# Shared-expert output matmuls moved to the first five steps of an expert loop, with one weight load and one transposition moved as well

### Which function is being tuned?

```python
scores = jax.nn.sigmoid(x @ router_w)                 # 64 experts, top 8 of 4 groups of 8
...
hb = jax.nn.silu(jnp.einsum('nd,edf->nef', xb, ex_w1)) * jnp.einsum('nd,edf->nef', xb, ex_w3)
routed = jnp.einsum('nef,efd->nd', hb * gb[..., None], ex_w2)
shared = jnp.einsum('nf,fd->nd', jax.nn.silu(x @ sh_w1) * (x @ sh_w3), sh_w2)
return routed + shared
```

### Which lines change?

1. The table `SECOND` goes. `second_groups(j)` puts group 0 in step 0 and groups 2j-1 and 2j in steps 1 to 4.
2. In a step of TensorE the groups stand behind mm1(j) and the pick, ahead of mm2(j-1) and of the transpositions of h(j). The wait for `sw2` moves from `second` to step 0, at that same place.
3. SP loads `w_pj` at the middle of the loop (it waits for mm1 of the first 23 steps), ahead of the second `half_pass`, not behind it.
4. VectorE does `turned_rows(64, 0)` ahead of `first_index(2)`.

The groups' matmuls, banks and additions are the same.

```diff
-    SECOND = {4 * n + 4: (n,) for n in range(NY)}
-    assert [n for j in sorted(SECOND) for n in SECOND[j]] == list(range(NY))
...
+        def second_groups(j):
+
+            if j > NP_:
+                return []
+            return [2 * j - 1, 2 * j] if j else [0]
...
-            half_pass(more * STEPS + HS, lambda p: HP + p, HP)
-            sp.wait_ge(s_mm1, more * STEPS + (max(SECOND) + 1))
+            sp.wait_ge(s_mm1, more * STEPS + HS)
             for n in range(2):
                 sp.dma_start(w_pj[:, :, n], w_ple_proj[0, :, 512 * n:512 * n + 512].rearrange("(c p) n -> p c n", p=P)
                              ).then_inc(s_pj, 16)
+            half_pass(more * STEPS + HS, lambda p: HP + p, HP)
...
             dve.tensor_tensor(hh, hu, hs, ALU.mult).then_inc(s_hsh, 1)
+            turned_rows(64, 0)
             first_index(2)
-            turned_rows(64, 0)
...
-                    for n in SECOND.get(j, ()):
+                    for n in second_groups(j):
                         add_second(ys, n)
...
                     if n >= 3:
                         pe.wait_ge(s_yd, ys + (n - 2))
-                    else:
-                        pe.wait_ge(s_sh2, 16)
...
                 def step(base, r, j):
                     b = j % 2
-                    for n in SECOND.get(j, ()):
-                        second(r * NY, n)
...
+                    if j == 0:
+                        pe.wait_ge(s_sh2, 16)
+                    for n in second_groups(j):
+                        second(r * NY, n)
                     if j:
                         mm2(base, r, j - 1)
```

### What does the profiler show before the change?

The page is one execution under the profiler, slowest core; times in us unless marked ns, Lnnn a source line. Parts: engine busy times, 40 slices in busy tenths (PEclk is TensorE's granted clock), DMA queues, the critical chain, the costliest instruction groups (busy, mean ns, idle before and its releaser), DMA issues.

```text
span 1025.7 us, 16640 instructions
## 1 busy us (share of the span) xinstructions
PE 974.4 (95%) x6109; PEld 432.6 (42%) x6109; DVE 453.5 (44%) x1319; ACT 146.0 (14%) x358; POOL 348.9 (34%) x439
## 2 busy tenths in 40 slices
PE   7999999999999899999999999899997999999996
PEld 5777655555554332333333333333322233333443
DVE  3411222344568635444443444344443443342885
ACT  3100023401022000001010011000100000112332
POOL 6000321310143544444444444344443444440132
PEclk9999999999999899999999999999998999999999
DMA  8033214222066989999999999999999999988932
GB/s 273 10 93 104 82 54 138 81 76 65 35 238 268 373 330 377 393 415 406 413 413 405 410 412 413 412 402 403 412 402 402 388 404 401 398 330 325 422 140 82
DMA packets 76118, 297.54 MB, mean 290 GB/s; under 512 B 15622, under 2 KB 26062, under 8 KB 49149
## 3 DMA queue, kind: packets, MB, share of 16 engines
q1 hardware_dynamic: 60133, 258.68, 64.8%
q0 software_dynamic: 15904, 37.79, 9.6%
HBM read 276.56 MB, written 31.50 MB: 300 GB/s over the span
## 4 chain that ended last, share of the span: by engine, by line
PE 78%; DMA 11%; DVE 4%; issue 3%; POOL 2%; ACT 0%; SPq 0%; DVEq 0%; POOLq 0%; ACTq 0%
PE bank L2331 32%; PE bank L1982 22%; PE bank L2326 7%; PE bank L2429 5%; DMA arena<-in_ex_w 3%; DMA ring<-in_ex_w 3%; DMA arena<-xs_dram,slot 2%; PE bank L1988 2%; DMA arena<-y_dram 1%; PE bank L2381 1%; PE bank L2159 1%; PE bank L2086 1%; PE bank L2076 1%; POOL arena L988 1%; DMA x<-in_x_prompt 1%
## 5 line engine op out<-in xcount | busy, mean ns | idle before, releaser
L2331 PE MATMUL bank<-arena 128*32 128x512 f32 x1440 | 272.0, 596 | 3.4 <-issue 2.0
L988 POOL DMA_INDIRECT arena<-xs_dram,slot x192 | 209.3, 1090 | 71.8 <-issue 64.1
L2331 PE MATMUL bank<-ring,arena 128*32 128x512 f32 x864 | 215.3, 604 | 3.8 <-DMA arena<-in_ex_w 3.7
L1004 POOL DMA_INDIRECT y_dram<-arena,outrow x46 | 47.1, 1023 | 273.3 <-DVE slot L1773 200.8
L2331 PE MATMUL bank<-xT,arena 128*32 128x512 f32 x576 | 115.2, 606 | 8.0 <-DMA ring<-in_ex_w 8.0
L2331 PEld LDWEIGHTS bank<-arena 128*32 128x32 f32 x1440 | 70.5, 110 | 104.0 <-issue 100.2
L1982 PE MATMUL bank<-xT,ring 128*128 128x288 f32 x384 | 93.4, 406 | 0.0
L1787 DVE STREAM_TRANSPOSE arena<-arena 128x1024 f32<-128x1024 f32 x48 | 59.7, 1244 | 58.4 <-DMA arena<-xs_dram,slot 56.6
L2331 PE MATMUL bank<-mixpj,arena 128*32 128x512 f32 x384 | 84.7, 594 | 0.0
L1852 DVE SCALAR_TENSOR_TENSOR arena<-bank,gate,arena 128x256 f32<-128x256 f32 x46 | 22.3, 485 | 136.4 <-ACT arena L1198 136.3
L1982 PEld LDWEIGHTS bank<-xT,ring 128*128 128x128 f32 x384 | 72.9, 190 | 20.5 <-issue 0.5
(11 more groups left out here) (422 smaller groups left out, 1264.1 us busy)
## 6 DMA issues: line engine op xcount, KB each, us to landing
arena<-in_ex_w SPq DMA_DIRECT2D x78, 1024.0 KB
ring<-in_ex_w SPq DMA_DIRECT2D x50, 1024.0 KB
xT<-in_ex_w SPq DMA_DIRECT2D x28, 1024.0 KB
mixpj<-in_ex_w SPq DMA_DIRECT2D x24, 1024.0 KB
arena<-y_dram SPq DMA_DIRECT2D x18, 1024.0 KB, 11.1
wide<-in_ex_w SPq DMA_DIRECT2D x12, 1024.0 KB
ring<-in_w_in SPq DMA_DIRECT2D x5, 2048.0 KB, 9.6
ring<-in_w_out SPq DMA_DIRECT2D x2, 2048.0 KB, 9.3
```

Source lines behind the costliest of these rows:

```text
L988: pool.indirect_dma_start(xg[b][:, 256 * a:256 * a + 256], None, xs_quarter, bass.IndirectOffsetOnAxis(slot[k][:, a:a + 1], 0), bounds_che ...
L1004: pool.indirect_dma_start(y_dram, bass.IndirectOffsetOnAxis(outrow[b][:, 0:1], 0), og[b], None, bounds_check=K * T - 1, oob_is_err=False). ...
L2331: ins = pe.matmul(b[t, :], lhs[:, t], rhs(home(own if lane < 3 else common)), start=start, stop=stop)
```

### How fast was the old version?

| | |
|---|---|
| time, median of 3 runs | 1027.44 us (1026.35 to 1029.94) |
| the profiled execution | 1027.44 us, span of its instructions 1025.7 us |
| TensorE busy | 974.4 us, 95% of the span |
| VectorE, GpSimd, ScalarE busy | 453.5, 348.9, 146.0 us |
| data moved by DMA | 297.54 MB, mean 290 GB/s |
| HBM read, written | 276.56 MB, 31.50 MB |
| expert loop | from about 346 to 923 us of the span |

### What was expected?

TensorE paces the DMA engines at the loop's start; later the full DMA engines bound it. Stream 15 late, plus 2.6 for w_pj, less 1.7 for group 8, is 15.9 on 1027.4: 1043 us, range 1031 to 1050.

### What happened to the run time?

Slower: a run takes 1.6% more time than it did.

The changed kernel takes 1043.39 us (1041.36 to 1045.85, 4 runs) against 1026.89 us for before (1025.77 to 1029.94, 4 runs): ratio 1.0156, 95% interval 1.0126 to 1.0188, so 13 to 19 us slower; I take 16.0 us, by the ratio, for the loss. The profiled execution took 1042.08 us, its span 1040.3.

What follows compares the result with a forecast made beforehand.

Steps and rivals of the forecast that it cites:

- the step on turned_rows: Ahead of the loop: earlier turning lets mm1(0) start 0 to 1.8 us earlier, worth nothing behind the wait for sw2.
- the sign by which I wanted to know that I was wrong: Wrong if the start's DMA share is as before, or TensorE's waits for weights do not grow by over 10 us.
- TensorE paces the transfers at the start: Loop start: SP has nothing to issue until TensorE frees places for weights; DMA share 0.81 to 0.91 from 360 to 390 us.
- the two issues: SP's weight issues at 387.66 and 425.64 us, needing mm1(3) and mm1(6): claimed 11.9 and 16.9 us later.
- my term for the stream: Weights' stream after the start: without slack from 463 us on, so the landing for mm1(34) is 15 us late.
- Step 0: First loop step: TensorE waits some 3 us for sw2, then runs group 0; 4.0 to 6.0 us later, taken as 5.
- The clock: After the new wait for sw2, TensorE partly at 1.2 GHz instead of 2.4, costing up to 2.0 us.
- The term of 2.6 us: Middle of the loop: w_pj's 1.05 MB delays the weights ahead of mm1(34) by 2.6 us; its old place was hidden.
- Group 8: Behind mm1(34): this shared group no longer follows the last long wait for weights, gaining 1.7 us, which can be lost.
- the absorbed start: Rival, loop start: the stream refills and absorbs most delay; +2 to +4 us, 1029.5 to 1031.5; chance 0.11.
- The other side: Rival, mm1(34): its wait does not shift with issues, TensorE bounds and waits vanish; -3.5 us, 1024; chance 0.08.
- The compounded waits: Rival, many loop steps: TensorE waits, at half clock after each; +22 to +28 us, 1050 to 1055; chance 0.06.

Runs made afterwards that it cites:

- experiment 5: Before with every shared group's matmuls done twice at the old places: 1.0033, +3.4 us.
- experiment 6: The changed kernel with every shared group's matmuls done twice, in steps 0 to 4: 1.0340 to before, +34.8 us.
- experiment 1: The changed kernel with parts 3 and 4 undone, so only the groups and their wait for sw2 moved: 1.0149 to before, +15.3 us.
- experiment 3: Before with only turned_rows(64, 0) put ahead of first_index(2): 0.9994, -0.6 us.
- experiment 8: Before with four extra 1 MB copies to unused DRAM on SP's queue at the middle of the loop: 1.0090, +9.2 us.
- experiment 9: Before with four extra 1 MB copies to unused DRAM issued behind the last expert's weights: 1.0071, +7.3 us.
- experiment 2: The changed kernel with w_pj loaded at its old place behind the experts' weights: 1.0146 to before, 1.0 us below the changed kernel.
- experiment 4: Before with turned_rows(64, 0) ahead of first_index(2) and the nine groups at steps 12, 14, ... 28: 1.0001.
- experiment 11: Before with the nine groups at steps 9, 12, ... 33 and the start of the loop as before: 0.9993.
- experiment 10: Before with groups 0 to 3 at steps 2 to 5 and 4 to 8 at steps 20, 24, ... 36: 1.0043, +4.4 us.

### Why was the prediction right, and where it was not?

1043 us was forecast with a range of 1031 to 1050; 1043.39 came. The main mechanism, early TensorE work that starves the weights' stream, is borne out. The closeness is partly luck, as terms were off in opposite directions, and two things failed: the step on turned_rows, and the sign by which I wanted to know that I was wrong.

- *TensorE paces the transfers at the start.* Shown by the stretches after, and by experiments 5 and 6. Delay of the two issues: 11.8 and 14.6 us against 11.9 and 16.9 forecast. The changed kernel's loop began earlier by 1.4 us in its profile (last transposition 341.65, before 343.04); counted from there they are 13.1 and 16.0.
- *The stream has no slack afterwards.* 406 to 407 GB/s from 470 to 900 us in before, the changed kernel and experiment 6 alike. mm1(34) began at 792.9, forecast 793. That match is luck: counted from the start of the loop it is 19.1 us later (451.2 less 432.1), where 17.6 was forecast. In experiment 1, without w_pj in the middle, it is 17.9 later, where my term for the stream was 15.
- *Step 0.* `sw2` landed 15.1 us after its issue (14.7 assumed); TensorE waited 3.62 us. mm1(1) began 18.35 us after the last transposition ahead of the loop, against 13.33 (356.37 less 343.04): +5.0, and I had taken 5 between 4.0 and 6.0.
- *The clock.* It fell behind the wait, as feared, at a smaller price than behind the one ahead of mm1(0). The finer stretches of the changed kernel show it at half, that is at 1.2 GHz, from 358.5 to 362 us:

```profile
358.50:360.00 1.50, 1.50 (x7) 0.32 (x3) 0.52 (x1) 0.00 (x0) 0.00 (x0) 0.50 0.93 393
360.00:362.00 2.00, 2.00 (x13) 0.56 (x16) 1.95 (x9) 0.37 (x1) 0.00 (x0) 0.55 0.07 29
```

  Group 0 took 2.3 us (357.04 to 359.36), not 1.9, and mm1(1) 7.9 (360.00 to 367.87), not 7.0: 1.3 us together, where I had allowed 0 to 2.0 and taken 1. Of that, 0.9 us falls in mm1(1), behind the step 0 that my term was for. The Trainium skill ("TensorE: Matmul & The Clock Gate", "Why this matters for your kernels") warns that an idle gap between bursts of matmuls brings the clock down to half; the trace agrees.
- *turned_rows.* The step "mm1(0) could start near 344.2" failed. I took the turning for the last thing that mm1(0) waits for; the drain of the pick's bank by `first_index(2)` is as late. That mm1(0) came at 344.35 is due to the earlier start of the whole loop; after the last transposition it came only 0.3 us sooner than in before (2.7 against 3.0). I had priced the swap at nothing because `sw2`'s wait would hide a gain; experiment 3, which has no such wait, shows that there was hardly a gain to hide.
- *w_pj.* The term of 2.6 us was probably too large. In the middle a megabyte costs 2.3 us (experiment 8), near my price. I had counted the old place as free; experiment 9 makes that doubtful, and if its 1.8 us a megabyte hold for the first one too, the move is worth some 0.5 us. Experiment 2 finds 1.0 with an uncertainty of about 4, so the size stays open. The Trainium skill ("DMA: Bandwidth & Descriptors", "Rules for kernel authors") has it that with an early issue and a late wait a transfer's fixed setup cost overlaps with compute. In this kernel, whose DMA engines are full in both places, the extra copies of experiments 8 and 9 were hidden in neither.
- *Group 8.* From mm1(34) to the last transposition of the loop the changed kernel needed 144.6 us (792.89 to 937.5), before 147.6 (775.15 to 922.7): 3.0 gained, 1.7 forecast. Nearly all of the rest is a wait that I had overlooked. I wrote that behind mm1(34) TensorE has no wait for weights, but before waits there once more, ahead of mm2(34), and the changed kernel does not:

```profile
797.32 0.63 PE L2331 MATMUL bank<-arena 128*32 128x512 f32 x3 [1.17 <-DMA ring<-in_ex_w]
```

  Experiments 4 and 11 also have no group behind mm1(34) and are no faster in all, so such a gain need not show in the time.
- *The sum.* The groups cost 15.3 us (experiment 1), where my terms give 15 - 1.7 = 13.3, so the stream's term was too small by some 2 to 3 us; w_pj and the turning together make the rest, 0.7 us of 16.0 with an uncertainty of about 4, where I had 2.6.
- *What I said would refute me* was too narrow: waits for weights were to grow by over 10 us, and by name they grew by 6.9. By that sign I would have been wrong. TensorE's busy time from 470 to 900 us fell by 13.8 us (411.47 to 397.66), so the idle time is there, but a good part is booked as "issue" (6.3 us more), and 3.0 more are for VectorE's one-hot matrices (5.4 at L1752, against 2.4 at L1748 in before). The largest wait booked as "issue" (4.35 us, ahead of mm1(24)) has no releaser that the profile names; that it is for weights is argued, not shown.

Of the rivals, the absorbed start fails by experiments 1, 6 and 10. The other side fails too: mm1(34) shifted with the late issues and with the added traffic. The compounded waits did not come: TensorE does wait in more steps, but its granted clock from 470 to 900 us is 0.97 against 0.98, and the time lies below 1050.

### What carries over to other kernels?

Where one engine frees buffers for a stream that later turns out to be the bound, look at the transfer share in the first steps of the loop, not at the busy share of the whole. Work of the freeing engine put there cost about its full length at the end here; the same work put where the stream is the bound cost about a fifth of it. Taking work off helps only until the next chain (here, it seems, the gathers) sets the pace. A transfer that is moved between two places where the queue is full may be paid for in both: price the difference, not the new place.

### What did the runs show that I had not expected?

A gather of one step took 13.11 us to land beside four 1 MB copies issued on another queue, against 8.76 in the changed kernel, and held up TensorE; here traffic that nobody waits for was not free. Fifteen microseconds of additional TensorE work in a loop in which TensorE is busy 554 of 576.7 us cost 3.4 us. And the missing transfer time, read off one stretch, gave the loss to within 4 us in each of the runs in which the groups were moved or doubled early (16.0 for 16.0, 15.7 for 15.3 and for 15.0 in experiments 1 and 2, 13.0 for 14.3, 31.6 for 34.8, 1.2 for 4.4 in experiment 10). For a loss of a few microseconds it is too rough.
